# Two tiles of x loaded in both layouts instead of turned on TensorE, in a decoder layer on eight cores

## The diff under test

Tiles 3 and 4 join tiles 5 to 10: they are loaded by model dimension and by token, the split reads the loaded tile instead of PSUM, and their turns are gone from the list of steps. `TURNED`, the number of tiles turned on TensorE, falls from 5 to 3. The ring's order is now rows 0, 1, 2, columns 3, rows 3, columns 4, rows 4, columns 5 and so on. Weight piece 3 is issued before the rows of tile 4. Chunks 3 and 4 wait for the whole tile's low part.

```diff
-TURNED = LOCAL_TILES
+TURNED = 3
 X_LOADS = [("rows", j) for j in range(TURNED)] + [(k, j) for j in range(TURNED, TILES) for k in ("columns", "rows")]
 X_RING = 6
...
-    steps += [("squares", 3), ("chunk", 2, 0), ("read", 1)] + turn_x(3) + [("x_inv", 2), ("weigh", 3), ("chunk", 2, 1), ("piece", 2)]
-    steps += [("chunk", 3, 0), ("read", 2)] + turn_x(4) + [("squares", 4), ("constants",), ("weigh", 4), ("chunk", 3, 1), ("read", 3), ("piece", 3), ("x_inv", 3)]
+    steps += [("squares", 3), ("chunk", 2, 0), ("read", 1), ("x_split", 3), ("x_inv", 2), ("weigh", 3), ("chunk", 2, 1), ("piece", 2)]
+    steps += [("chunk", 3, 0), ("read", 2), ("x_split", 4), ("squares", 4), ("constants",), ("weigh", 4), ("chunk", 3, 1), ("read", 3), ("piece", 3), ("x_inv", 3)]
...
-            for at, j in zip((2, 4, 6, 9, 11, 13), range(TURNED, TILES)):
+            for at, j in zip((2, 4, 6, 9, 11, 13), range(LOCAL_TILES, TILES)):
...
             load_w(2)
+            load_x("columns", 3)
             load_x("rows", 3)
+            load_x("columns", 4)
+            load_w(3)
             load_x("rows", 4)
-            load_w(3)
             load_w(4)
...
-                if kind == "kv_a":
+                if kind == "kv_a" and t < TURNED:
                     freed(pe, ("turn_x", t, half))
-                elif kind == "kv_b" and u == 0 and t >= TURNED:
+                elif (kind == "kv_a" or kind == "kv_b" and u == 0) and t >= TURNED:
                     pe.wait_ge(x_lo_done, t - TURNED + 1)
```

## The program it belongs to

```python
def rms_norm(t, gain):
    t32 = t.astype(jnp.float32)
    y = t32 * lax.rsqrt(jnp.mean(t32 * t32, axis=-1, keepdims=True) + EPS)
    return (y * gain.astype(jnp.float32)).astype(t.dtype)

def reference(x, positions, attn_norm_gain, w_in, ...):
    ...
        hn = rms_norm(h, attn_norm_gain[layer])
        proj = hn @ w_in[layer]
        qa, ka, va, qb, kb, vb = jnp.split(proj, SPLITS, axis=-1)
        ...
        mix = jnp.concatenate([oa.reshape(b, s, WIDTH_QA), ob.reshape(b, s, WIDTH_B)], axis=-1)
        h = h + mix @ w_out[layer]
        hn = rms_norm(h, mlp_norm_gain[layer])
        h = h + jnp.square(jax.nn.relu(hn @ w_up[layer])) @ w_down[layer]
```

## The kernel as it stood

| | before |
|---|---|
| time, median of 3 runs | 502.73 us |
| lowest and highest of the 3 | 501.02 and 516.06 us |
| profiled execution, its time | 501.88 us |
| its span, slowest core (core 0) | 500.1 us |
| spans of the eight cores | 496.7 to 500.1 us |
| PE (TensorE) busy | 483.1 us, 97% |
| DVE (VectorE) busy | 305.6 us, 61% |
| ACT (ScalarE) busy | 241.0 us, 48% |
| POOL (GpSimd) busy | 131.0 us, 26% |
| bytes moved by DMA | 60.22 MB, mean 120 GB/s |

### One profiled run, no edit

The page is one execution under the profiler, slowest core; times in us unless marked ns, Lnnn a source line. Parts: engine busy times, 40 slices in busy tenths (PEclk is TensorE's granted clock), DMA queues, the critical chain, the costliest instruction groups (busy, mean ns, idle before and its releaser), DMA issues. The chain is left out here.

```text
span 500.1 us, 9246 instructions; the slowest of 8 cores (496.7 to 500.1 us)
## 1 busy us (share of the span) xinstructions
PE 483.1 (97%) x3513; PEld 455.0 (91%) x3513; DVE 305.6 (61%) x590; ACT 241.0 (48%) x457; POOL 131.0 (26%) x280
## 2 busy tenths in 40 slices
PE   6999798999999999999999999999999999999996
PEld 6989798999999999999999898878899988999885
DVE  5587766787348673488767547283555455554554
ACT  3566743645326543446555343273544455444550
POOL 0487947572534542336303200000000000000000
PEclk9899989999999999999999999999999999999999
DMA  6934921211003010023220321284555555456622
GB/s 143 359 116 164 317 92 64 85 43 43 1 2 103 26 43 1 1 85 128 85 85 1 129 84 42 107 258 165 187 169 185 198 190 186 170 189 197 191 97 84
DMA packets 17756, 60.22 MB, mean 120 GB/s; under 512 B 2224, under 2 KB 2480, under 8 KB 17712
## 3 DMA queue, kind: packets, MB, share of 16 engines
q1 hardware_dynamic: 17712, 59.63, 35.6%
HBM read 58.57 MB, written 1.05 MB: 119 GB/s over the span
## 5 line engine op out<-in xcount | busy, mean ns | idle before, releaser
L1143 PE MATMUL proj_ps<-w_hi,xT_hi 128*128 128x256 f32 x456 | 133.8, 294 | 1.9 <-DVE w_lo L924 1.1
L1145 PE MATMUL proj_ps<-w_hi,xT_lo 128*128 128x256 f32 x456 | 129.6, 284 | 0.0
L1144 PE MATMUL proj_ps<-w_lo,xT_hi 128*128 128x256 f32 x456 | 129.5, 284 | 0.0
L1143 PEld LDWEIGHTS proj_ps<-w_hi,xT_hi 128*128 128x128 f32 x456 | 87.7, 192 | 3.0 <-DVE w_lo L924 1.4
L1144 PEld LDWEIGHTS proj_ps<-w_lo,xT_hi 128*128 128x128 f32 x456 | 87.8, 193 | 0.1
L1145 PEld LDWEIGHTS proj_ps<-w_hi,xT_lo 128*128 128x128 f32 x456 | 87.7, 192 | 0.0
L1393 ACT ACTIVATE relu<-up_ps 128x256 f32<-128x256 f32 x28 | 10.8, 386 | 82.2 <-PE up_ps L1271 82.2
L1428 DVE CAST hidden_hi<-hidden 128x256 fp32r<-128x256 f32 x28 | 8.2, 293 | 66.5 <-ACT hidden L1395 66.5
L748 ACT ACTIVATE own_rows<-proj_ps,x_inv 128x128 f32<-128x128 f32 (+1 forms) x57 | 21.7, 381 | 52.8 <-PE proj_ps L1145 49.2
L1408 DVE TENSOR_TENSOR w_lo<-w_stage,w_hi 128x1024 fp32r<-128x1024 f32 x33 | 39.3, 1223 | 3.2 <-ACT w_hi L1374 3.2
L1102 PE MATMUL t_ps<-ident,probs 128*128 128x128 f32 x216 | 33.3, 277 | 4.0 <-DMA probs<-x_in 2.3
(11 more groups left out here) (222 smaller groups left out, 1151.4 us busy)
## 6 DMA issues: line engine op xcount, KB each, us to landing
w_stage<-w_up_in SPq DMA_DIRECT2D x32, 512.0 KB, 4.3
w_stage<-w_down_in SPq DMA_DIRECT2D x32, 512.0 KB, 3.3
w_stage<-w_in_in SPq DMA_DIRECT2D x16, 512.0 KB, 4.8
w_stage<-w_out_in SPq DMA_DIRECT2D x8, 512.0 KB, 3.3
probs<-x_in SPq DMA_DIRECT2D x6, 512.0 KB, 8.9
mix<-x_in SPq DMA_DIRECT2D x4, 512.0 KB, 10.8
w_stage<-w_in_in SPq DMA_DIRECT2D x4, 256.0 KB, 7.1
v_b<-x_columns_in SPq DMA_DIRECT2D x2, 512.0 KB, 7.1
```

Source lines behind the costliest of these rows:

```text
L1143: nc.tensor.matmul(out, xT_hi[:, t, k, :], hi[:, :, k, :], start=(k == 0), stop=False)
L1144: nc.tensor.matmul(out, xT_hi[:, t, k, :], lo[:, :, k, :], start=False, stop=False)
L1145: ins = nc.tensor.matmul(out, xT_lo[:, t, k, :], hi[:, :, k, :], start=False, stop=(k == KT - 1))
```

## Timing with the edit

The changed kernel takes 504.18 us (median of 8 runs), the kernel before 502.66 us (8 runs beside it). Some runs of both kernels lay far above the others and are left out of the ratio.

What follows compares the result with a forecast made beforehand. TensorE was taken as close to busy in the first 36 us but also bound by waits for VectorE and GpSimd. Saved turns, whole-tile waits and absorption summed to 0, giving 502.3 us, likely between 500.4 and 504.5 us.

Steps and rivals of the forecast that it cites:

- The forecast of no change, 502.3 us: Whole kernel: predicted time 502.3 us, with gains and losses summing to 0 within about half a microsecond.
- within 2%: Whole kernel: time within 2% of before, chance 0.97; faster by over 2% 0.01, slower by over 2% 0.02.
- the sum of 0: Whole kernel: what is gained before 36 us is absorbed by later waits, net 0 within about half a microsecond.
- The turns cost TensorE 2.1 us: Tiles 3 and 4: removing 16 transposes, eight of which took 1.04 us, saves TensorE about 2.1 us.
- VectorE needs 1.22 us for a whole tile.: Splits of tiles 3 and 4: VectorE's instruction for a whole tile was put at 1.22 us.
- Keep nearly their old work: Splits of tiles 3 and 4: ScalarE goes from 1.09 to 1.05 us, VectorE needs 1.22 us per whole tile.
- Whole tiles give back perhaps half a microsecond each: Chunks 3 and 4: waiting for a whole tile instead of its first half loses perhaps half a microsecond each.
- the step at 36 us: TensorE's step at 36.14 us, after 1.07 us idle for VectorE's low part of a weight piece; stays within 0.3 us.
- the 3.2 us wait for GpSimd at 62 us: TensorE's 3.18 us idle before the turn at 62.54 us, for GpSimd's normalised queries; absorbs any gain still left.
- The 1.05 MB are hidden: Added load ahead of weight pieces 3 and 4 and tile 5: 3.1 us at 341 GB/s, expected to be hidden.
- The rival, a late load for 507 us: Late load delays GpSimd's scaling of piece 3 or 4 by 3.1 us, plus TensorE clock loss: 507 us; no separate chance.

## Review

### Why the prediction was right in part and wrong in its sum

The main cause of the slower time is that VectorE's subtractions for tiles 3 and 4 now read both operands from SBUF and take turns with GpSimd. GpSimd loses 0.86 us at tile 3 (its small `x_var` takes 1.05 us instead of 0.19) and VectorE 1.2 us at tile 4 (2.50 us instead of 1.28), and weight piece 3 comes 2.1 us late; a stretch at half the TensorE clock after the waits goes with another 0.7 us on three cores, which were not the last to end. With one operand copied to PSUM by ScalarE and nothing else changed in the work of GpSimd, the subtractions took 1.2 us, `x_var` 0.19 us, and the kernel took 1.0001 times the time of before (0.9980 to 1.0021), against 1.0032 (1.0017 to 1.0047) for the change as made.

- **The forecast of no change, 502.3 us.** Measured 504.18 us against 502.66, 0.32% slower. The range of 500.4 to 504.5 us held by 0.3 us, and "within 2%" held, but that was the width of the range and not its working: the sum of 0 has no term for what happened. The projection of the first queries (chunk 5) started 2.7 us later behind the first product of the projection.
- **The turns cost TensorE 2.1 us.** Right as a size, two times 1.04 us. Worth nothing, as forecast: with the 16 transposes put back into the changed kernel, it took 1.0038 times the time of before, and the wait for VectorE shrank from 4.1 to 2.4 us.
- **"VectorE needs 1.22 us for a whole tile."** This is the step that failed. The 1.22 us came from a tile split at 49.81 us, where VectorE started 0.15 us ahead of GpSimd's next multiplication, and it was GpSimd that took longer. The operation beside that row, in the trace of the kernel before, core 0:

```profile
49.96 1.54 POOL L851 TENSOR_TENSOR own_rows<-own_rows,g_inv 128x256 f32<-128x256 f32 x1
```

The 17 larger operations of that line of the kernel took 0.83 to 1.05 us. At tiles 3 and 4 GpSimd multiplies whole weight pieces, 1.9 us each, and had started first; there VectorE's instruction took 1.49 and 2.50 us. "Keep nearly their old work" counted columns and left out where the operands lie: the old split read one of them from PSUM.
- **Whole tiles give back perhaps half a microsecond each.** Too small. TensorE waited 1.6 and 2.5 us. What is left without the turn-taking was seen with one operand in PSUM: 1.4 and 0.7 us, about 2 us in all, which is what the turns had cost. With the splits cut in halves and both operands in SBUF the kernel stayed at 1.0025 times before, and the two halves of tile 4 took 4.30 us.
- **TensorE waits for VectorE's weight piece at 36 us and for GpSimd's queries at 62 us, neither depends on the turns, and so the step at 36 us stays within 0.3 us.** Wrong for both. VectorE reached weight piece 3 at 35.76 us on core 7, at 33.35 before. And what GpSimd computes there is on the way to VectorE's weight piece 2 and to its own norms.
- **Whatever is gained is absorbed by the 3.2 us wait for GpSimd at 62 us.** The wait stayed, 3.3 us, but a wait absorbs a delay of TensorE only if its producer stays in place. GpSimd moved with the rest, and the whole delay passed through.
- **The 1.05 MB are hidden.** Right. With the added loads and their order alone, the kernel took 0.9981 times the time of before (0.9969 to 0.9994). The rival, a late load for 507 us, did not come about.
- **What the trace of before already showed.** On core 7 of before the two scalings of weight pieces 3 and 4 took 4.82 us and the one ahead of them 1.89: the pair is 1.0 us over twice the single one, and in that stretch VectorE makes the low part of weight piece 2, with both operands in SBUF. The PSUM splits in the same stretch took 1.28 us for two halves, as everywhere.

### What to carry to other kernels

When an operand moves from PSUM to SBUF, price the VectorE instruction in the stretch where it will run, with what GpSimd does there and with which of the two starts first, and not from a row of the same shape elsewhere. Price GpSimd's neighbour too, because the delay can land on a small operation that others wait for. Where a split or a subtraction must run beside GpSimd, keep one operand in PSUM; here, cutting the instruction or moving it to another place beside GpSimd only changed which instruction waited.

### What the runs showed of the hardware

- A VectorE subtraction of 128x1024 with both operands in SBUF took 1.22 us alone or when it had started ahead of GpSimd, and 1.49, 2.00 or 2.50 us when one of GpSimd's multiplications was under way; cut in two, 4.30 us for both parts. With one operand in PSUM it took 1.21 to 1.23 us on all eight cores, beside the same multiplications.
- A GpSimd operation on two columns took 0.19 us, and 1.05 us when VectorE's subtraction from SBUF was under way.
- The loss depends on who starts first. In the changed kernel seven of the eight cores show 1.05 us on that operation. On core 2 GpSimd's operation came ahead of the subtraction, took 0.19 us, and the subtractions took 1.23 and 1.49 us. It lost elsewhere: a sum of squares that takes 1.21 us on the others took 2.91 us, its TensorE had the lower clock for 6.8 us from 26.2 us on, and chunk 5 began no earlier there (23.4 us behind chunk 0).
